# Token norms of three projections: transposes moved into the products, and the order of the norm's steps changed

**Profile.** One profiled execution on the slowest core, in us unless ns is written; L12 is line 12 of the kernel. 1 busy time (PEld: TensorE's weight loads), 2 busy tenths in 40 slices (PEclk: granted clock), 3 DMA queues, 4 the chain that ended last, 5 costly groups with the idle time before them and its releaser, 6 DMA issues.

```text
span 1461.1 us, 18237 instructions
## 1 busy us (share of the span) xinstructions
PE 1409.7 (96%) x7096; PEld 1154.7 (79%) x7096; DVE 888.3 (61%) x1571; ACT 589.3 (40%) x1019; POOL 146.9 (10%) x250
## 2 busy tenths in 40 slices
PE   4999999999999999999999999998999999999998
PEld 3789888888698788887886787776888878887886
DVE  7777877764468777773556438887357544443223
ACT  4533444445543334332215426776444333332112
POOL 2002100000211111110112001222121000000000
PEclk9999999999999999999999899999999999999999
DMA  9437433321046655553651221212126333232331
GB/s 333 142 93 224 145 102 116 97 92 30 29 146 201 184 163 184 182 164 98 205 186 45 87 72 58 59 59 72 44 78 184 99 92 96 87 101 87 101 89 70
DMA packets 168668, 171.51 MB, mean 117 GB/s; under 512 B 5269, under 2 KB 140806, under 8 KB 168582
## 3 DMA queue, kind: packets, MB, share of 16 engines
q1 hardware_dynamic: 154224, 119.59, 27.0%
q0 software_dynamic: 13824, 50.34, 10.6%
q10 hardware_dynamic: 534, 0.41, 0.1%
HBM read 168.22 MB, written 2.10 MB: 117 GB/s over the span
## 4 chain that ended last, share of the span: by engine, by line
PE 82%; DVE 8%; ACT 4%; issue 3%; POOL 2%; DMA 1%; SPq 0%; ACTq 0%; DVEq 0%; POOLq 0%
PE ps L624 19%; PE ps L552 15%; PE ps L554 15%; PE ps L553 15%; PE ps L1076 3%; PE ps L783 3%; PE ps L890 3%; PE ps L854 2%; ACT prob L1689 2%; PE ps L606 1%; PE ps L595 1%; DVE prob L2340 1%; PE ps L1193 1%; PE ps L911 1%; PE ps L674 1%
## 5 line engine op out<-in xcount | busy, mean ns | idle before, releaser
L552 PE MATMUL ps<-hhi,whi 128*128 128x512 f32 (+1 forms) x1008 | 396.7, 394 | 5.2 <-DVE hlo L1876 4.6
L1801 DVE TENSOR_TENSOR wlo<-raw,whi 128x1024 fp32r<-128x1024 f32 x200 | 244.0, 1221 | 241.7 <-ACT whi L1299 241.6
L554 PE MATMUL ps<-hhi,wlo 128*128 128x512 f32 (+1 forms) x1008 | 388.6, 386 | 0.0
L553 PE MATMUL ps<-hlo,whi 128*128 128x512 f32 (+1 forms) x1008 | 388.1, 385 | 0.0
L1299 ACT ACTIVATE whi<-raw 128x1024 fp32r<-128x1024 f32 x200 | 210.1, 1052 | 258.2 <-PE ps L624 175.7
L552 PEld LDWEIGHTS ps<-hhi,whi 128*128 128x128 f32 x1008 | 190.0, 188 | 46.7 <-issue 6.4
L554 PEld LDWEIGHTS ps<-hhi,wlo 128*128 128x128 f32 x1008 | 189.9, 188 | 41.6
L553 PEld LDWEIGHTS ps<-hlo,whi 128*128 128x128 f32 x1008 | 190.3, 189 | 39.3 <-issue 1.0
L1926 DVE SCALAR_TENSOR_TENSOR macc<-mraw,csil,macc 128x256 f32<-128x256 f32 x294 | 142.2, 484 | 14.1 <-DMA mraw<-in_mod_ffn_w_dram 5.0
L624 PE MATMUL ps<-whi,ghi 128*128 128x512 f32 x352 | 110.7, 395 | 1.7 <-DVE tmp L2279 1.7
L624 PE MATMUL ps<-wlo,ghi 128*128 128x512 f32 x352 | 110.9, 396 | 0.0
(11 more groups left out here) (276 smaller groups left out, 2046.7 us busy)
## 6 DMA issues: line engine op xcount, KB each, us to landing
mraw<-in_mod_ffn_w_dram POOLq DMA_DIRECT2D x48, 512.0 KB, 4.0
raw<-in_ffn_w_gate_dram SPq DMA_DIRECT2D x44, 512.0 KB, 3.8
raw<-in_ffn_w_up_dram SPq DMA_DIRECT2D x44, 512.0 KB, 3.7
raw<-in_ffn_w_down_dram SPq DMA_DIRECT2D x44, 512.0 KB, 3.6
mraw<-in_mod_mix_w_dram POOLq DMA_DIRECT2D x32, 512.0 KB, 3.9
raw<-in_a_w_qkv_dram SPq DMA_DIRECT2D x28, 512.0 KB, 4.0
mstart<-in_mod_mix_w_dram SPq DMA_DIRECT2D x8, 1024.0 KB, 14.6
mraw<-in_kv_mod_w_dram POOLq DMA_DIRECT2D x16, 512.0 KB, 3.8
```

The costliest lines, as they stand in the source:

```text
L552: pe.matmul(out_, whi[:, slot, cols], rhs_hi, start=first, stop=False)
L553: pe.matmul(out_, whi[:, slot, cols], rhs_lo, start=False, stop=False)
L554: return pe.matmul(out_, wlo[:, slot, cols], rhs_hi, start=False, stop=last)
L1801: dve.tensor_tensor(wlo[:, slot, :], raw[:, slot, :], head, ALU.subtract).then_inc(*at.here(lo_ready, ahead))
```

**Starting point.**

- median of 3 runs: 1463.88 us (1463.5 to 1464.41)
- profiled execution, its own time: 1462.9 us
- span of that profile: 1461.1 us
- busy TensorE / VectorE / ScalarE / GpSimd: 1409.7 / 888.3 / 589.3 / 146.9 us
- `PE` share of the chain that ended last: 82% (DVE 8%, ACT 4%, issue 3%, POOL 2%)
- output of layer 0's attention, 374 to 409 us: TensorE 31.70 of 35.00 us busy, clock 1.00
- first down projection's end, 777 to 819 us: TensorE 37.40 of 42.00 us busy, clock 0.92
- output of layer 1's attention, 1043 to 1088 us: TensorE 43.23 of 45.00 us busy, clock 1.00

**Computes.**

```python
for l in range(2):
    h = rms_norm(x, norm_pre_mix[l]) * (1 + scale) + shift      # from c, per feature
    y = dilated_mixer(h, ...) if l == 0 else diff_mixer(h, k_sh, v_sh, ...)  # both end in o @ w_o
    x = x + gate * rms_norm(y, norm_post_mix[l])
    h = rms_norm(x, norm_pre_ffn[l]) * (1 + scale) + shift
    y = (gelu(conv(h @ w_gate)) * (h @ w_up)) @ w_down          # 2816 inner features
    x = x + gate * rms_norm(y, norm_post_ffn[l])
# before layer 1: hk = rms_norm(x, kv_norm) * (1 + scale) + shift; k = rope(hk @ w_k); v = hk @ w_v
```

**Change tried.**

`turn_x(0)` and `turn_x(1)` move ahead within the products: in layer 0's attention output ahead of the last two rows of the last tile, in the down projection ahead of the first two rows of the last tile, in layer 1's attention output into the products of tile 2. The down projection keeps four rows of weights for its last pass over the tiles in place of three; the fourth lies in a part of `ghi` and `glo` whose rows have been used (`SPARE`). In the token stage, `fronts`, `backs`, `heads` and `rests` of the first pair stand ahead of the squares of tile 3, and in layer 1's attention output (`last_apart`) ahead of those of tile 2 too; the splits of the next three chunks move with them. `keep_warm` has 8 matmuls in place of 24 at these three places. Some buffers move so that they do not overlap, and the last heads of layer 0 are split somewhat later. In `token_stage`, `last_apart=True` is passed for layer 1's attention output alone.

```diff
-    WARM, WARM_START, WARM_SUMS = 24, 8, 12
+    WARM, WARM_START, WARM_SUMS = 8, 8, 12
...
+        with ExitStack() as odd_mem:
+            row7 = [sb(name, [P, D], F32R, odd_mem) for name in ("row7_hi", "row7_lo")]
...
@@ -204,6 +206,7 @@
             oA = sb("oA", [P, PAIRS, NT, P], F32, l0_mem)
             masks = sb("masks", [P, (6 * CLASSES + 2) * P], BF16, l0_mem)
         with ExitStack() as o_mem:
+            sb("o_before", [P, 2 * DT, T], F32, o_mem)
             ohi = sb("ohi", [P, PAIRS, T], F32R, o_mem)
             olo = sb("olo", [P, PAIRS, T], F32R, o_mem)
             last_row_hi = sb("last_row_hi", [P, D], F32R, o_mem)
...
-        buffers_a = token_buffers("a", 8 * 1024)
-        buffers_ffn = token_buffers("f", 43 * 512)
+        buffers_a = token_buffers("a", 14 * 1024)
+        buffers_ffn = token_buffers("f", 42 * 512)
         buffers_b = token_buffers("b", 16 * 1024)
...
-            a, j = ((khi, klo), 2 * (k - 3)) if k < 7 else ((hhi, hlo), 0)
-            return tuple(part[:, j:j + 2, :].rearrange("p a n -> p (a n)") for part in a)
+            if k == 7:
+                return row7[0][:], row7[1][:]
+            return tuple(part[:, 2 * (k - 3):2 * (k - 3) + 2, :].rearrange("p a n -> p (a n)") for part in (khi, klo))
+
+        SPARE = [part[:, FT - 6:FT - 4, :].rearrange("p a n -> p (a n)") for part in (ghi, glo)]
...
@@ -698,30 +704,29 @@
                     for t in (0, 1):
                         token_products(hi, lo, (at.n["chunk"] + k) % 3, t, k, k == 0, False)
                 spreads()
-                for k in range(kt - 3):
+                rows = 4 if norms else 3
+                for k in range(kt - rows):
                     if k >= lead:
                         operands(k)
                     for t in range(2 if k < lead else 0, NT):
                         mm = token_products(hi, lo, at.at("chunk", 3), t, k, k == 0, False)
                     mm.then_inc(*at.here(chunk_used))
                     at.passed("chunk")
-                slots = [(at.n["chunk"] + b) % 3 for b in range(3)]
+                last_rows = [(whi[:, (at.n["chunk"] + b) % 3, :], wlo[:, (at.n["chunk"] + b) % 3, :]) for b in range(3)] + [SPARE]
                 for t in range(NT):
-                    for b in range(3):
+                    for b in range(rows):
                         if t == 0:
-                            operands(kt - 3 + b, b)
-                        mm = token_products(hi, lo, slots[b], t, kt - 3 + b, kt == 3 and b == 0, b == 2)
+                            operands(kt - rows + b, b)
+                        if norms and t == NT - 1 and b < 2:
+                            turn_x(b)
+                        mm = row_products(hi, lo, *last_rows[b], t, kt - rows + b, False, b == rows - 1)
                         if t == NT - 1:
                             mm.then_inc(*at.here(chunk_used, b))
-                            if b == 1 and norms:
-                                turn_x(0)
                     if t < NT - 1:
                         mm.then_inc(*at.here(y_done))
                         at.passed("ydone")
-                at.passed("chunk", 3)
+                at.passed("chunk", rows)
                 if norms:
-                    turn_x(1)
-
                     pe.wait_ge(*at.done(u_ready, 2))
                     keep_warm(WARM, ps[:, 4, :])
                 else:
...
@@ -1030,13 +1035,14 @@
                 mm.then_inc(*at.here(y_done))
                 at.passed("ydone")
                 for k in range(2 if early == 3 else 0, 3):
+                    if k == 2:
+                        turn_x(0)
                     mm = products(3, k)
                     if k:
                         mm.then_inc(chunk_used.sems[0], 3 - k)
-                turn_x(0)
+                turn_x(1)
                 products(3, 3).then_inc(*at.here(chunk_used, 3))
                 at.passed("chunk", PAIRS)
-                turn_x(1)
 
                 pe.wait_ge(*at.done(u_ready, 2))
                 keep_warm(WARM, ps[:, 4, :])
...
@@ -1257,17 +1263,16 @@
                     products(t, 7).then_inc(*at.here(y_done))
                     at.passed("ydone")
                 for k in range(HEADS_B):
+                    if k in (4, 6):
+                        turn_x(k // 2 - 2)
                     mm = products(2, k)
                     if k < 2:
                         mm.then_inc(*at.here(chunk_used, k))
                 mm.then_inc(*at.here(y_done))
                 at.passed("ydone")
                 for k in range(2, HEADS_B):
-                    if k == HEADS_B - 1:
-                        turn_x(0)
                     products(3, k).then_inc(*at.here(chunk_used, k))
                 at.passed("chunk", HEADS_B)
-                turn_x(1)
 
                 pe.wait_ge(*at.done(u_ready, 2))
                 keep_warm(WARM, ps[:, 4, :])
...
+                    if k == kt - 4 and norms:
+                        act.wait_ge(*at.done(w_landed, 2))
+                        act.wait_ge(*at.done(chunk_used, -2))
+                        act.activation(SPARE[0], raw[:, (at.n["chunk"] + 2) % 3, :], ACT.Copy).then_inc(*at.here(hi_ready, 2))
+                    else:
+                        split_head()
...
@@ -1371,18 +1378,23 @@
                     square_y(0)
                     square_x(0)
                     square_y(1)
-                    square_y(2)
                     square_x(1)
-                    split_next()
-                    square_y(3)
-                    square_x(2)
+                    if not last_apart:
+                        square_y(2)
                     for n, norm in enumerate(norms):
                         fronts(0, norm, n)
                     heads(0, norms[0])
-                    square_x(3)
+                    if last_apart:
+                        square_y(2)
+                        square_x(2)
+                    split_next()
+                    square_y(3)
+                    if not last_apart:
+                        square_x(2)
+                    split_next()
                     for norm in norms[1:]:
                         heads(0, norm)
-                    split_next()
+                    square_x(3)
                     split_next()
                     for n, norm in enumerate(norms):
                         fronts(1, norm, n)
...
                     def head_of_o(n, bank):
+                        act.wait_ge(*at.done(ps_ready, PAIRS * CLASSES - 1))
                         act.wait_ge(*at.done(o_turned))
                         act.activation(classed_o(ohi, n), classed(ps[:, bank, :]), ACT.Copy).then_inc(*at.here(s_chain))
...
                     normalised(1, 0)
-                    head_of_o(0, 1)
                     chunk()
                     at.passed("tjob")
+                    head_of_o(0, 1)
                     normalised(1, 1)
                     read_prob(0)
                     exp(3, 0)
...
-            token_stage(HEADS_B, buffers_b, [(hhi, 4, FFN[1])], split_ahead=HEADS_B - 3)
+            token_stage(HEADS_B, buffers_b, [(hhi, 4, FFN[1])], split_ahead=HEADS_B - 3, last_apart=True)
...
+                    if k == kt - 4 and norms:
+                        dve.wait_ge(*at.done(hi_ready, 2))
+                        dve.tensor_tensor(SPARE[1], raw[:, (at.n["chunk"] + 2) % 3, :], SPARE[0].bitcast(F32),
+                                          ALU.subtract).then_inc(*at.here(lo_ready, 2))
+                    else:
...
@@ -1888,16 +1906,22 @@
                     added(0)
                     gained(1)
                     added(1)
-                    gained(2)
-                    added(2)
-                    split_next()
-                    gained(3)
+                    if not last_apart:
+                        gained(2)
                     for n, norm in enumerate(norms):
                         backs(0, norm, n)
+                    rests(0, norms[0])
+                    if last_apart:
+                        gained(2)
+                        added(2)
+                    split_next()
+                    if not last_apart:
+                        added(2)
+                    gained(3)
                     added(3)
-                    for norm in norms:
+                    split_next()
+                    for norm in norms[1:]:
                         rests(0, norm)
-                    split_next()
                     split_next()
                     for n, norm in enumerate(norms):
                         backs(1, norm, n)
...
                     rest_of_chunk()
-                    last_rest_of_o(0, 1)
                     rest_of_chunk()
                     maxima(3)
                     at.passed("tjob", 8)
                     pair_columns(14, 2)
+                    last_rest_of_o(0, 1)
                     last_rest_of_o(1, 0)
...
-            token_stage(HEADS_B, buffers_b, [(hhi, hlo, 4, FFN[1])], split_ahead=HEADS_B - 3)
```

(15 more changed lines are left out.)

**Outcome.** Change in run time: +0.35%.

The changed kernel takes 1468.01 us (median of 16 runs, 1465.65 to 1473.23) against 1464.3 us for the kernel before (16 runs, 1458.47 to 1464.86). The ratio is 1.0035, with a 95% interval of 1.0026 to 1.0044: slower by about 5 us by the means of the executions (1468.3 against 1463.3 us) and by 3.7 by their medians. The profiled execution took 1468.17 us, its span is 1466.4 us; before, the span was 1461.1 us.

The account below looks back on a forecast made before the run. The prediction took TensorE's wait for a chain over four engines to bound the three token stages; -4 (layer 1's output), +4 (layer 0's output) and +1 us (down projection) gave 1465.0 us, 8 in 10 from 1460.8 to 1469.0.

Parts of the forecast that it names:

- two events: In each token stage: the first pair's normed operand and tile 3's diagonal were said to set the stage's end.
- layer 0's output: Layer 0's attention output: entry gains about 1 us, but tile 3's diagonal comes at about 411; some 4 us more.
- the down projection: Transposes come 4 us earlier, but the same order delays `added(3)`; turns 2 us earlier to 3 us later, about 1 us more.
- The gain: Layer 1's attention output: entry near 1070, turns of tiles 2 and 3 end at 77.5 instead of 81.4; 4 us less.
- the sum of +1 us: Over the three token stages: -4 + 4 + 1 us, giving 1465.0 us; chance of same 0.44.
- The way to the other side: Layer 0 and down projection: no queue meets tile 3's roots, earlier entries count, about 1458 us; chance of faster 0.26.

**Why the prediction was wrong, and where it was right.**

The main cause: in the output of layer 0's attention and in the down projection, the new order puts tile 2's add and square behind the first pair's norm, and tile 3's steps queue behind them on VectorE and GpSimd. The diagonal of tile 3 then comes so late that TensorE waits 3.89 and 5.34 us for it, where it did not wait before. Moving these two steps alone back ahead of the norm took 7.1 us off the changed kernel (1468.01 to 1460.89 us) and left it 0.2% faster than the kernel before. Undoing the shorter filler did not help (1472.28 us).

- The prediction said that two events set the end of each stage: the first pair's operand, with which the next projection enters, and tile 3's diagonal. That was right. All three entries came about as forecast or earlier, and in two of three stages that was worth nothing, because the second event was later.
- The step that failed is the sizing of the two losses. They were forecast as +4 us (layer 0's output) and +1 us (the down projection) and measured 5.7 and 3.5 us in the profiled executions, as both were worked out only to the moment at which TensorE can turn tile 3. The turn behind each wait ran at a granted clock near half (0.55 and 0.50), the 1.2 GHz level, and took 3.50 and 3.75 us, where such a turn takes 1.95 us at full clock. The gain, forecast as 4 us, was 2.9. So the sum of +1 us, "no change that counts", was a small difference of larger terms, each of which erred to the same side by 1 to 2.5 us. The sign of each term was right. That 1468.01 us still lies in the forecast range of 1460.8 to 1469.0 us is owed to its width of 8 us.
- Layer 0's output: the diagonal came at 411.8 us, as forecast ("about 411") and by the queue on GpSimd that the prediction named. The time from the start of this stage to the first product of the down projection grew from 290.8 to 296.5 us. With fillers put into the wait the turn took 1.95 us, and this time was 1.1 us shorter (one execution).
- The down projection: the diagonal was put at up to 3 us later than the turns of before and came 3.7 us later, with the 6.3 us lost ahead of it taken off (816.85 against 806.85 us). The squares of x of tile 3 wait for its add, done at 811.8, and GpSimd's root and diagonal then took 3.6 us beside VectorE's rests and split, where these steps take 1.4 us by themselves. The 3.5 us are not firm: 1.6 us came back right behind, and in the profile of before TensorE ran at half clock in this place, 5.2 us for matmuls that took 2.9 us at full clock. With the code of before and the clock up, the time from the first product of the down projection to the first column sums behind the keys was 164.0 us, in place of 166.7 in that profile; the loss against it is 6.2 us.
- Layer 1's output: the gain was forecast as 4 us and measured 2.9, in the changed kernel, and 3.1 with that stage's change alone. The turns moved into tile 2's products did what was said, and the entry came where it was forecast (near 1070 us, if the 8.2 us lost ahead of it are taken off). What was missing is a wait of 1.38 us for the last diagonal, which took GpSimd 1.63 us beside a split on VectorE, where one by itself takes 0.62.
- The way to the other side that the prediction named was that no queue delays tile 3's roots; the earlier entries would then count, and the kernel take about 1458 us. Moving the two steps took the queue away and gave 1460.89 us, but not by that way: the entry of layer 0's feed-forward came no earlier than before the change, its products ran at half clock at first (4.20 us in place of 2.92), and the first two stages took no less than the code of before at full clock (292.2 against 290.8 us, and 164.6 against 164.0). The 2.9 us by which this kernel beat the one before, by the ratio, are about the 3.0 us that the third stage gained.

Left open: the time from the start to layer 0's output, where the executions profiled differ by up to 3.6 us (375.5 to 379.1) without a change of what runs there that would explain it, and whether the change of the third stage makes executions with a higher clock more frequent. With that change alone the kernel took 1458.93 us, 5 us less than before by the ratio; at like mean clock it is 2.9 us, about the 3.1 us of its stage.

**What to carry to other kernels.**

When steps are put ahead on an engine that works in program order, list what they overtake, and follow each overtaken step to the last event that the next stage waits for; an earlier first operand is worth nothing if the second one comes later. A queue on a third engine carries the delay on: here GpSimd could not make tile 3's root, whose sum was there, until it had made tile 2's. And price a wait of TensorE with what comes behind it, since the matmuls behind a wait may run at half the clock: here that cost 1.5 to 1.8 us for each of the two late turns. Unused matmuls helped here only in the wait in which they stood.

**What the runs showed of the hardware.**

- TensorE's clock after a wait: behind idle times of 3.89, 4.20 and 5.34 us the 16 transposes of a turn took 3.50 to 3.75 us at a granted clock of 0.50 to 0.55; behind 0.19, 1.11 and 1.38 us they took 2.02 us. In between it went either way. Behind a wait of 3.02 us the same matmuls ran at 0.50 in one execution and at 1.00 in another; behind the entry waits of 2.48 and 2.49 us in the down projection they stayed at 1.00 in the changed kernel and fell to 0.50 after the first two in the kernel with two steps moved (803.45 to 806.40 us).
- GpSimd's diagonal, 128x128 from `identf` and one column, took 0.62 us by itself and 1.63 us when a split on VectorE (1.23 us, two SBUF operands) began just ahead of it. The Trainium skill ("SBUF — State Buffer", section "SBUF: two separate sides") says that these two engines share a pair of ports by an exclusive lock, which a VectorE instruction with two SBUF inputs takes against a GpSimd one that reads SBUF, so that the later one waits for the whole instruction. With the split at 410.09 to 411.32 and the diagonal at 410.18 to 411.81, the trace agrees, as far as the rough spans of GpSimd go.
